# Tile 0's expert slots in the fused stage: placed by TensorE work instead of evenly by block

## The diff under test

`slots_at` no longer divides the 68 slots evenly over the 44 blocks. A block counts three, and one more for every position of attention in it; the sum over the blocks is 160, and slots are given out by it. Up to three slots can then fall to one block, so ScalarE weighs all of `own[1:]`, and VectorE has a dot and an addition for a third slot. By the rule blocks 0 to 19 get 25 slots (30 before), blocks 20 to 35 get 27 (25), blocks 36 to 43 get 16 (13).

```diff
--- before.py
+++ after.py
@@ -1,4 +1,6 @@
 from contextlib import ExitStack
+
+import itertools
 
 import numpy as np
 
@@ -1120,7 +1122,9 @@
     IN = 3
 
     WEIGHTS_AT = 4
-    slots_at = lambda s: range(FRONT_SLOTS * s // STEPS, FRONT_SLOTS * (s + 1) // STEPS) if s < STEPS else ()
+
+    due = list(itertools.accumulate((3 + len(at) for at in at_step[0:STEPS]), initial=0))
+    slots_at = lambda s: range(FRONT_SLOTS * due[s] // due[-1], FRONT_SLOTS * due[s + 1] // due[-1]) if s < STEPS else ()
     w_view = w_in[0].rearrange("(k p) n -> p k n", p=P)
     fold = proj_d[0:F * P, :].rearrange("(i r) c -> i r c", r=F)
     mix_fold = mix_d[0:F * P, :].rearrange("(i r) c -> i r c", r=F)
@@ -1382,8 +1386,8 @@
                     take_back(s - 1)
                 if s >= 2 and B.kind(s - 2) == "g":
                     root(head_of(s - 2))
-                if len(own) > 1:
-                    slots.weigh(act, own[1] // R, own[1] % R)
+                for n in own[1:]:
+                    slots.weigh(act, n // R, n % R)
                 if s % 4 == 3 and s // 4 + 1 < PH:
                     picker.exponentials(act, s // 4 + 1)
                 for pos in at_step[s][3:]:
@@ -1483,6 +1487,9 @@
                     position(pos)
                 if len(own) > 1:
                     slots.add(dve, own[0] // R, own[0] % R)
+                if len(own) > 2:
+                    slots.dot(dve, own[2] // R, own[2] % R, slots.h2[:])
+                    slots.add(dve, own[1] // R, own[1] % R)
                 if s == STEPS:
                     slots.add(dve, (FRONT_SLOTS - 1) // R, (FRONT_SLOTS - 1) % R)
                 if s // 4 + 1 < PH:
```

## What the kernel has to compute

```python
def one_block(args):
    xb, eb, gb = args
    ub = expert_u[eb].astype(jnp.float32)
    a = jax.nn.gelu(jnp.einsum('td,thkd->thk', xb.astype(jnp.float32), ub))
    vb = expert_v[eb].astype(jnp.float32)
    return jnp.einsum('thk,thkd->td', gb * a, vb)
```

## Where the time went without the edit

| what | value |
|---|---|
| time, median of three | 3943.64 us (3943.22 to 3957.79) |
| profiled execution, its own time / span | 3951.8 / 3949.9 us |
| TensorE busy | 3041.5 us (77%) |
| VectorE busy | 2118.7 us (54%) |
| ScalarE busy | 883.0 us (22%) |
| GpSimd busy | 1260.6 us (32%) |
| bytes moved by DMA | 1462.56 MB, mean 370 GB/s |
| projection matmuls of the fused stage (L1597) | x1408, 722.2 to 1350.3 us |
| dot of a slot (L1052) / addition (L1072) | 2289 / 2344 ns |

### Profiler output for the unedited kernel

The page is one execution under the profiler, slowest core; times in us unless marked ns, Lnnn a source line. Parts: engine busy times, 40 slices in busy tenths (PEclk is TensorE's granted clock), DMA queues, the critical chain, the costliest instruction groups (busy, mean ns, idle before and its releaser), DMA issues.

```text
span 3949.9 us, 34618 instructions
## 1 busy us (share of the span) xinstructions
PE 3041.5 (77%) x11614; PEld 1664.6 (42%) x11614; DVE 2118.7 (54%) x3304; ACT 883.0 (22%) x2189; POOL 1260.6 (32%) x1120
## 2 busy tenths in 40 slices
PE   4697667788999877498877777777777777777776
PEld 2676556545565566455332322232323232322221
DVE  1114230677765654564655555566666665555543
ACT  1012111212443410211322222222222232222212
POOL 0100000334443232143444334334444433434442
PEclk8898878989999988799999999999999999999998
DMA  9899779799998798698999999999999999999997
GB/s 388 285 341 325 243 254 370 284 385 367 328 354 307 275 335 319 241 355 334 391 422 422 422 422 422 422 422 422 422 422 422 422 422 421 422 422 422 422 422 314
DMA packets 406787, 1462.56 MB, mean 370 GB/s; under 512 B 43753, under 2 KB 231025, under 8 KB 266385
## 3 DMA queue, kind: packets, MB, share of 16 engines
q0 software_dynamic: 151312, 1092.12, 67.1%
q1 hardware_dynamic: 229130, 354.70, 25.5%
q10 hardware_dynamic: 26224, 14.18, 1.2%
HBM read 1427.19 MB, written 38.52 MB: 371 GB/s over the span
## 4 chain that ended last, share of the span: by engine, by line
issue 25%; POOL 14%; DMA 13%; DVE 1%; ACT 0%; POOLq 0%; PE 0%; SPq 0%; DVEq 0%; ACTq 0%; PEldq 0%
DMA slots_u<-in_expert_u_dram,experts 11%; POOL slots_u L2171 6%; POOL exp_v_more L2172 4%; POOL slots_v L2172 3%; DMA slots_u<-in_expert_u_dram,exp_experts_s 1%; DVE slots_u L1052 0%; DMA exp_gain_s<-mods_d 0%; DVE exp_y L2193 0%; POOLq L2167 0%; DVE exp_y L2194 0%; PE exp_acc L2369 0%; ACT exp_acc L2271 0%; ACT exp_y L2270 0%; ACT L2273 0%; DVE exp_onehot L1883 0%
## 5 line engine op out<-in xcount | busy, mean ns | idle before, releaser
L2321 PE MATMUL exp_acc<-slots_v,exp_diag 128*128 128x512 f32 x1600 | 754.7, 617 | 256.9 <-ACT exp_diag L2261 245.0
L2321 PE MATMUL exp_acc<-exp_v_more,exp_diag 128*128 128x512 f32 x1568 | 749.3, 628 | 220.6 <-ACT exp_diag L2261 220.0
L1052 DVE CUSTOM_DVE_ANT_0 slots_u<-slots_u,exp_h_odd 128x2048 f32<-128x2048 f32 x256 | 586.8, 2292 | 536.8 <-DMA slots_u<-in_expert_u_dram,experts 534.2
L2171 POOL DMA_INDIRECT slots_u<-in_expert_u_dram,experts x392 | 384.6, 981 | 1048.6 <-DVE slots_dots L1052 960.5
L1052 DVE CUSTOM_DVE_ANT_0 slots_u<-slots_u,slots_h 128x2048 f32<-128x2048 f32 x256 | 584.6, 2289 | 245.9 <-DMA slots_u<-in_expert_u_dram,experts 206.9
L2321 PEld LDWEIGHTS exp_acc<-slots_v,exp_diag 128*128 128x128 f32 x1600 | 296.1, 194 | 715.5 <-ACT exp_diag L2261 400.8
L2321 PEld LDWEIGHTS exp_acc<-exp_v_more,exp_diag 128*128 128x128 f32 x1568 | 298.7, 198 | 669.7 <-issue 454.3
L1597 PE MATMUL front_low<-front_hT,front_w 128*128 128x384 f32 x1408 | 494.7, 502 | 34.0 <-DMA front_w<-in_w_in_dram 22.6
L1058 ACT ACTIVATE slots_gelu<-slots_dots 128x1 f32<-128x1 f32 x520 | 105.5, 203 | 1630.9 <-DVE slots_dots L1052 1622.4
L1039 POOL DMA_INDIRECT slots_u<-in_expert_u_dram,experts x120 | 224.7, 1873 | 671.7 <-DVE hT L1072 652.7
L1072 DVE SCALAR_TENSOR_TENSOR hT<-slots_v,slots_weight,hT 128x2048 f32<-128x2048 f32 x116 | 272.0, 2344 | 203.3 <-ACT slots_weight L1065 202.3
(11 more groups left out here) (382 smaller groups left out, 2344.0 us busy)
## 6 DMA issues: line engine op xcount, KB each, us to landing
w<-in_w_in_dram SPq DMA_DIRECT2D x22, 2048.0 KB, 11.2
front_w<-in_w_in_dram SPq DMA_DIRECT2D x44, 1024.0 KB, 16.3
ada_ada_w<-in_w_ada_dram SPq DMA_DIRECT2D x16, 2048.0 KB, 23.2
first_ada_w<-in_w_ada_dram SPq DMA_DIRECT2D x16, 2048.0 KB, 14.6
out_w<-in_w_out_dram SPq DMA_DIRECT2D x16, 2048.0 KB, 21.1
route_w<-in_w_q_dram SPq DMA_DIRECT2D x16, 2048.0 KB, 18.7
out_ada_w<-in_w_ada_dram SPq DMA_DIRECT2D x8, 2048.0 KB, 19.7
route_ada_w<-in_w_ada_dram SPq DMA_DIRECT2D x8, 2048.0 KB, 17.9
```

Of the source, the lines that this page charges most:

```text
L1052: self.nc.vector.tensor_tensor_reduce(u, u, h2, 1.0, 0.0, ALU.mult, ALU.add, self.dots[:, e:e + 1])\
L2171: pool.indirect_dma_start(slots.u[:, j], None, slots.U, at).then_inc(slots.u_in[j], 16)
L2321: last = nc.tensor.matmul(acc[:, c * N:(c + 1) * N], lhsT, rows[:, c * N:(c + 1) * N], **flags)
```

## On the chip

The edit hardly moved the run time (-0.44%).

Over 20 runs each, the changed kernel took 3934.32 us (median; 3914.03 to 3948.08) and the kernel before 3950.5 us (3937.21 to 3966.58). The ratio is 0.9956, 95% interval 0.9944 to 0.9967: faster by 0.44%, about 17 us (the medians differ by 16.2 us).

What follows compares the result with a forecast made beforehand. TensorE's in-order stream was taken to set the fused stage's pace, held up by weight loads on full transfers. Removing 17 us of waits and 6 us of restarts, giving back 4 and 1, made -18 us: 3926 us, range 3908 to 3941.

Steps and rivals of the forecast that it cites:

- bytes: First 20 blocks of the fused stage: 10.5 MB leave the crowded part, worth 25.6 us of transfer at 409 GB/s.
- VectorE's and ScalarE's share of slots per block: First 20 blocks: follow-up runs' rival, gain from fewer slots to work off per block; the prediction gave it no chance.
- 23 were forecast: Ahead of attention: 17 us of waits for weights plus 6 us of slow restarts removed.
- Three quarters of the waits for weights removed: First 20 blocks, 720 to 1000 us: TensorE's four waits total 22.6 us; 17 us of them counted as removed.
- Slow restarts: First 20 blocks: TensorE restarts slowly after a wait for weights; four restarts of 2.2 us, 6 us counted as removed.
- The 9.3 us wait for stored keys ahead of the first attention: Ahead of the first attention unit: stays, because it hangs on a store and a load the rule does not move.
- One new wait of 4 us in blocks 20 to 35: Blocks 20 to 35: two more slots add 4.2 MB; one wait of half the old size with restart, 4 us back.
- A full share alone: Blocks 20 to 35: DMA shares of 0.93 to 1.00 before two more slots, beside the 4 us priced for a wait.
- The third slot of block 43: Last block of the fused stage: costs VectorE up to 4.6 us, of which 1 us was counted.
- 5 us for two reasons: From block 20 on: given back, 4 us for a new wait and 1 us for block 43's third slot.
- The later stages do the same work: Behind the fused stage: all later stages do the same work, so they add nothing to the sum of -18 us.

## Afterwards

### Why the prediction was right

The main cause of the gain is bytes: the change takes 10.5 MB of gathers out of the first 20 blocks of the fused stage (the projection and attention of tiles 1 to 3, with tile 0's expert slots beside them), where full transfers made TensorE wait for weights. Up to the first attention 89.2 MB moved instead of 100.1, at the same 368 to 371 GB/s. Shown from both sides: the even placement with ten v gathers of 1.05 MB left out there took 0.9920 of the time before (0.9895 to 0.9945), and attention began 237 us behind the first projection matmul instead of 270; the changed placement with ten copies of 1.05 MB added, eight of them there, took 1.0005 (0.9991 to 1.0019) and began it after 267 us, where the change alone has 242.5. VectorE's and ScalarE's share of slots per block was the rival: with the gathers left out VectorE was busy as long as before in that part (200.2 us for 201.4) and the gain came; with the copies added it was busy as in the changed kernel (179.6 us for 179.3) and the gain was gone. The forecast was 3926 us, 18 us faster; the runs gave 3934.32 us and a gain of about 17 us (0.44%), inside its range.

The sum was right, but partly by luck, as several of its terms were off and made up for each other. One profile is good to some 7 us in the part ahead of attention, so that part is read in the mean of the three profiles with the old placement there (two of the kernel before, one with only slot 65 moved) and of the two with the new one (the changed kernel, and the same without a third slot in block 43): 266.6 and 243.9 us, 22.8 us apart where 23 were forecast.

- **Three quarters of the waits for weights removed, 17 us forecast: mis-sized.** The mechanism was right; the size was 9.4 us in these means (12.3 us between the first two profiles, 22.6 to 10.3 us, and only 3.8 us against a second profile of the kernel before, 14.1 us). A long wait of 10.1 us is left, about 90 us into the stage. It is 10.1 and 10.2 us in the two kernels with the new placement and 5.5 to 7.7 us in the three profiles with the old one; why it grew is not shown. It is gone in the even placement with the v gathers left out, and 16.3 us with copies added to the change, so bytes bear on it as well. The weights are issued by SyncE, the gathers by GpSimd; TensorE waited for weights 22.6 us, 10.3 us after the change and 0 us with v gathers left out. The Trainium skill (DMA: Bandwidth & Descriptors, section "Issuing engines are not separate DMA queues") says that transfers started by different engines run on the same 16 DMA engines and interleave; the trace agrees, by those 22.6, 10.3 and 0 us.
- **Slow restarts, 6 us forecast.** TensorE was busy 6.4 us less for the same matmuls ahead of attention (in the means; 7.4 us between the first two profiles): between 825 and 850 us the granted clock went from 0.74 to 1.00. Before, six matmuls behind a wait of 6.5 us took 4.21 us instead of 2.0, which is 1.2 GHz instead of 2.4. The Trainium skill (TensorE: Matmul & The Clock Gate, section "HAM oscillation — how this bites in real kernels") tells of waits for transfers between groups of matmuls after which the clock is at half; those 4.21 us agree.
- **The 9.3 us wait for stored keys ahead of the first attention was to stay: this step failed.** The load that ends it brings stored values. It fell to 3.3 us, and was 5.1 us in the changed kernel without a third slot in block 43, 5.3 us less in the means. (The last 1.7 us of the 22.8 are TensorE's waits for ScalarE.) The wait was held to hang on a store and a load that the change does not move, but the traces show the store moving: ScalarE's copy of a key or value block waits for the store of the block before to land (42.9 us in all between 720 and 1000 us before, 7.9 us after), and the loads wait for the last store. That last store left 14.8 us before TensorE ran out of projection work in all three kernels with about 10 MB less there, and 6.2 to 13.2 us before it in the four other profiles. In the even placement with less the wait was 8.4 us all the same, as the loads began 12.4 us behind that store, not 8.2 us as in the changed kernel. This is read from the traces; no run moved the store alone.
- **One new wait of 4 us in blocks 20 to 35: did not come.** Between 1000 and 1200 us the DMA share rose from 0.91 to 0.99 with no idle TensorE, and the piece from the first attention to block 38's attention took 249.6 us for 252.1. A block lasts about 14 us there, not 10.8, and a weight load has that much longer to land. A full share alone was the wrong sign to price a wait by.
- **The third slot of block 43, up to 4.6 us of VectorE, was counted as 1: mis-sized.** From the last projection matmul of the stage to the first one of the output projection, the three kernels with a third slot there took 60.9 to 63.9 us and the four profiles without it 56.5 to 58.5 us, 4.8 us apart in the mean. VectorE's two extra passes of 2.3 us come where TensorE has only small matmuls left, and in two of the three kernels TensorE waited 4.56 us for VectorE there. TensorE ran most of that end at half clock, but so it did for some 16 us in the second profile of the kernel before, so the clock is not the third slot's price alone.

Ahead of attention, a wait that was to stay made up for weights counted too high; behind it, the forecast gave back 5 us for two reasons, and the runs show 4.8 us for one of them. That these 4.8 us reach the total was not resolved (with the third slot alone moved in, 1.0015, 0.9997 to 1.0032). The later stages do the same work, as forecast; their time in the seven profiles, 2533.1 to 2548.9 us, does not follow the placement.

### What to carry to other kernels

Where a side stream of gathers shares the DMA engines with weight loads, place it by how long each block of the main stream gives its loads to land, not by the count of blocks. Judge a stretch by the main engine's waits, not by its DMA share: 1.03 with 412 GB/s went with 20% of idle TensorE (80.2 us busy of 100) while 0.99 with 375 GB/s went with none. And be wary of extra work of another engine in the last block, where nothing of the main stream is left to cover it: here it lengthened the end by 4.8 us, though the total did not resolve that. Before a profile is split into terms, take a second one of the same kernel: here the part ahead of attention differed by 7 us between two.

### What the runs showed of the hardware

TensorE ran at half clock through some 16 to 30 us of nearly gapless small matmuls at the end of the stage in six of the seven profiles; in the first profile of the kernel before it was some 4 us. In the changed kernel the fall came with a wait of 4.56 us. In the changed kernel without the third slot the last idle time before the fall was 2.19 us, and the pair of 64-row score matmuls then took 2.02 us three times over, with the granted clock at 0.70 from 1325 to 1350 us. When the fall comes differed between two executions of the unchanged kernel (30.1 and 26.3 us for the same end). What decides it was not tried.
